# Interleaving the mixer's stages across column blocks, and issuing the cache copies at 16 places, in a two-layer hybrid decoder on eight cores

## The chip, the cores and the metric

The kernel runs on all 8 cores of one Trainium2 chip. Each core computes one prompt sequence (2048 tokens) and four of the 32 sample tokens with its own caches; no data passes between cores. The time is that of the slowest core, in device microseconds, and the profile is of the slowest core.

## The reference

Two layers, each a mixer and a SwiGLU feed-forward network (FFN), on a residual stream of width 1024:

```python
h = rmsnorm(x, norm1_g[l])
proj = h @ w_in                                  # 1024 -> 9 pieces of 256
a_val, a_gate, q, k, v, c_x, c_b, c_c, d_u = jnp.split(proj, 9, axis=-1)
ga = a_val * sigmoid(a_gate)                     # A: causal depthwise conv, 31 taps, LayerNorm, silu
ya = silu(layernorm(depthwise_causal_conv(ap, conv_a_w) + conv_a_b, ln_a_g, ln_a_b))
ob = dilated_attn_prompt(q, k, v)                # B: 4 heads, (window, dilation) = (128,1), (512,4), (2048,16)
yc = c_b * depthwise_causal_conv(c_c * c_x, w3)  # C: 3 taps
yd = (multi_pool(d_u) @ pool_w) * pool_scale     # D: causal means over 2, 4, 8, 16 positions
x = x + concatenate([ya, ob, yc, yd]) @ w_out
x = x + swiglu(rmsnorm(x, norm2_g[l]), w_gu[l], w_down[l])
```

A final RMSNorm gives the result. Besides, the sample tokens' window caches (K and V: 2 layers x 4 sequences x 2048 rows x 256 values for each core) and three small states are returned shifted by one row, with the new row at the end.

## The kernel before, in words

A core's program consists of a prologue (loads, transposes of the input into the feature-major residual `XT`), `mixer_layer(0)`, `ffn_layer(0)`, `mixer_layer(1)`, `ffn_layer(1)` and an epilogue (final norm). Each of these is a block of its own: the engines meet at its end. Inside a block each engine has one list of instructions in the order in which the Python code emits them. Waits are found from named keys (`reads`, `writes`); an instruction without keys waits for nothing. DMAs issued with `eng="pool"` are in GpSimd's list, all others in that of the sync engine (SP).

**Weights.** All weights come in pieces of 1 MB (1024 rows of 1 KB), in a fixed list made by `build_pieces`. `next_piece` returns piece i, and on the way emits the cast (ScalarE, f32 to bf16) of piece i+1 from the staging buffer `WSTG` (2 slots) to `WBF` (3 slots), and the DMAs of the pieces up to i+2. The casts stand in ScalarE's list between the evacuations of PSUM.

**Mixer.** The 2048 columns are worked on in four blocks b of 512 (the four sample columns ride along with block 3). For each block:
- `emit_norm1`: squares on ScalarE, sum by matmul, and eight products on VectorE into `Hq`. It is emitted for block b+1 behind the attention of block b.
- nine input pieces in the order of `W_IN_ORDER`: 4 (V), 3 (K), 2 (q), 0 and 1 (value and gate of A), 5, 7, 6 (C), 8 (D). V is stored to memory and read back in other row orders through one buffer `VSTG`, five times, each time cast by VectorE (`V2`, then four parts of `V3`). All these DMAs stand in SP's list ahead of the next weight.
- `_mixer_D(part=0)`, running sums on VectorE, and `part=1`, two matmuls.
- four times `_attention_head`: 24 small jobs of mask and QK matmuls, exp on ScalarE, PV and denominator matmuls. Behind each head a quarter of the 62 VectorE instructions of the 31-tap convolution (`_convA_ops`, result `YA`) is emitted as `mid_ops`.
- `_mixer_A_ln`: LayerNorm and silu of `YA` into `MIXq`.
- four output pieces: 8 projections from `MIXq`, each added to `XT` by VectorE.

In block 3 `_sample_mix` and `_state_outputs` follow the LayerNorm. PSUM has eight buffers, four of them rotating in the mixer.

**Cache copies.** `_cache_copies` emits 16 copies of 2 MB (memory to memory, `ks<-ck`, `vs<-cv`) and 24 small ones into GpSimd's list at the start of the first mixer.

**FFN.** Five norms, then groups of up to three pairs of pieces (gate, up) and their down pieces; no weight waits for another engine's DMA there.

Of the kernel before, what the change touches and what calls it, by code (L numbers as in the profile page):

```python
# [12 lines left out]
T = 2048  # L13
NS = 4
TT = T + NS
D = 1024
# [6 lines left out]
W_IN_ORDER = (4, 3, 2, 0, 1, 5, 7, 6, 8)  # L23
FF_GROUPS = ((0, 1, 2), (3, 4, 5), (6, 7, 8), (9, 10))
NSTG = 2
NRING = 3
CAST_ENG = "act"


class Prog:  # L30
# [131 lines left out]
class Kern:  # L162
# [97 lines left out]
    def build_pieces(self):  # L260
        pcs = []
        for l in range(2):
            wi = self.w_in[l].rearrange("(k p) n -> p k n", p=128)
            wo = self.w_out[l].rearrange("(k p) n -> p k n", p=128)
            wg = self.w_gu[l].rearrange("(k p) n -> p k n", p=128)
            for b in range(4):
                for j in W_IN_ORDER:
                    pcs.append(("in", wi[:, :, 256 * j:256 * j + 256], None))
                for j in range(4):
                    pcs.append(("out", wo[:, :, 256 * j:256 * j + 256], None))  # L270
            for gi, grp in enumerate(FF_GROUPS):
                for p in grp:
                    pcs.append(("g", wg[:, :, 256 * p:256 * p + 256], None))
                    pcs.append(("u", wg[:, :, FF + 256 * p:FF + 256 * p + 256], None))
                for li, p in enumerate(grp):
                    src = self.w_down[l][256 * p:256 * p + 256, :].rearrange("(c q) n -> q c n", q=128)
                    pcs.append(("d", src, (gi % 2, li)))
        self.pieces = pcs
        self.pc_issued = 0
        self.pc_cast = 0  # L280
        self.pc_next = 0
        self.WD = None
# [86 lines left out]
            P.emit()  # L369

    def _cache_copies(self):
        if True:
            for l in range(2):
                for n in range(NS):
                    for src, dst in ((self.ck, self.ks), (self.cv, self.vs)):
                        self.dma("cpy", dst[l, n, 0:2047, :].rearrange("r c -> (r c)"),
                                 src[l, n, 1:2048, :].rearrange("r c -> (r c)"), eng="pool", is_out=True)
                    self.dma("cpy", self.aso[l, n, 0:29, :].rearrange("r c -> (r c)"),
                             self.sa[l, n, 1:30, :].rearrange("r c -> (r c)"), eng="pool", is_out=True)
                    self.dma("cpy", self.cso[l, n, 0:1, :].rearrange("r c -> (r c)"),  # L380
                             self.sc[l, n, 1:2, :].rearrange("r c -> (r c)"), eng="pool", is_out=True)
                    self.dma("cpy", self.pso[l, n, 0:14, :].rearrange("r c -> (r c)"),
                             self.spl[l, n, 1:15, :].rearrange("r c -> (r c)"), eng="pool", is_out=True)

    def _prologue_rest(self, XS, XSS, STA, STC, STP):
        P = self.P
# [98 lines left out]
    def _mixer_body(self, l, B):  # L485
        P = self.P
        Hq, MIXq, QTq, KT, V1, V2, V3 = B["Hq"], B["MIXq"], B["QTq"], B["KT"], B["V1"], B["V2"], B["V3"]
        GAq, CPq, PPq, SQ, RS, YA, MU, RSTD, T1 = (B[k] for k in ("GAq", "CPq", "PPq", "SQ", "RS", "YA",
                                                                "MU", "RSTD", "T1"))
# [7 lines left out]
        self.memset("pool", QTq[:, :, :], 0.0, writes=[f"QTq.{h_}" for h_ in range(4)])  # L497
        self.memset("pool", KT[:, :, :], 0.0, writes=["KT.i"])
        self.memset("pool", V3[:, :, :], 0.0, writes=["V3.i"])
        kvst_i = 0  # L500
        import os
        dbg = os.environ.get("KDBG", "9.9").split(".")
        dbg_b, dbg_l = int(dbg[0]), int(dbg[1])
        dbg_np = int(dbg[2]) if len(dbg) > 2 else 99
        for b in range(4):
            if b > dbg_b:
                break
            lvl = dbg_l if b == dbg_b else 9
            smp = (b == 3)
            ncol = 516 if smp else 512  # L510
            c0 = 512 * b
            def emit_norm1(bb):
                self.rmsnorm_cols(76, l, (lambda k: Hq[:, k, 0:512],), "Hq", 512 * bb, 512, bb, SQ, RS)
                if bb == 3:
                    self.rmsnorm_cols(76, l, (lambda k: Hq[:, k, 512:516],), "HqS", T, NS, 4, SQ, RS)
            if b == 0 or dbg_b < 9:
                emit_norm1(b)
            hreads = [f"Hq.{k}" for k in range(8)]
            hsreads = [f"HqS.{k}" for k in range(8)]
            if lvl < 2:  # L520
                break

            def proj_fm(W, wkey, c, evac, evac_s=None):
                pi = self.nps()
                for k in range(8):
                    self.mm(PSB[pi][:, 0:512], W[:, k, c * 128:(c + 1) * 128], Hq[:, k, 0:512], start=(k == 0),
                            stop=(k == 7), reads=[wkey] + hreads, writes=[f"ps{pi}"], sig=(k == 7))
                evac(PSB[pi][:, 0:512], f"ps{pi}")
                if smp and evac_s is not None:
                    pi = self.nps()  # L530
                    for k in range(8):
                        self.mm(PSB[pi][:, 0:NS], W[:, k, c * 128:(c + 1) * 128], Hq[:, k, 512:516], start=(k == 0),
                                stop=(k == 7), reads=[wkey] + hsreads, writes=[f"ps{pi}"], sig=(k == 7))
                    evac_s(PSB[pi][:, 0:NS], f"ps{pi}")

            for jn, j in enumerate(W_IN_ORDER):
                if jn >= dbg_np and lvl < 9:
                    break
                W, wkey = self.next_piece()
                if j in (3, 4):  # L540
                    dst = self.kp if j == 3 else self.vp
# [115 lines left out]
                                                             writes=["SPT.new"])))  # L657
                if j == 8:
                    self._mixer_D(l, b, B, part=0)
            if lvl < 3:  # L660
                break
            conv_ops = self._convA_ops(l, B)
            self._mixer_D(l, b, B, part=1)
            ptc = [0]
            nq_ = (len(conv_ops) + 3) // 4
            for h in range(4):
                self._attention_head(l, b, B, h, ptc, conv_ops[h * nq_:(h + 1) * nq_])
            if b < 3 and dbg_b >= 9:
                emit_norm1(b + 1)
            self._mixer_A_ln(l, B)  # L670
            if lvl < 4:
                break
            if smp:
                self._sample_mix(l, B)
                self._state_outputs(l, B)
# [9 lines left out]
            for j in range(4):  # L685
                W, wkey = self.next_piece()
                for c in range(2):
                    oc = 2 * j + c
                    pi = self.nps()
                    for k in range(8):  # L690
                        self.mm(PSB[pi][:, 0:512], W[:, k, c * 128:(c + 1) * 128], MIXq[:, k, 0:512], start=(k == 0),
                                stop=(k == 7), reads=[wkey] + mreads, writes=[f"ps{pi}"], sig=(k == 7))
                    self.tt("dve", self.XT[:, oc, c0:c0 + 512], PSB[pi][:, 0:512], self.XT[:, oc, c0:c0 + 512], ALU.add,
                            reads=[f"ps{pi}", f"XT.{oc}.{b}"], writes=[f"XT.{oc}.{b}"])
                    if smp:
                        pi = self.nps()
                        for k in range(8):
                            self.mm(PSB[pi][:, 0:NS], W[:, k, c * 128:(c + 1) * 128], MIXq[:, k, 512:516],
                                    start=(k == 0), stop=(k == 7), reads=[wkey] + msreads, writes=[f"ps{pi}"],
                                    sig=(k == 7))  # L700
                        self.tt("dve", self.XT[:, oc, T:TT], PSB[pi][:, 0:NS], self.XT[:, oc, T:TT], ALU.add,
                                reads=[f"ps{pi}", f"XT.{oc}.4"], writes=[f"XT.{oc}.4"])

    def _ln_silu(self, l, n, ya_fn, sq_fn, out_fn, yakeys, outkeys, MU, RSTD, T1, sqkeys=("CC.0", "CC.1")):
        PSB = self.PSB
# [253 lines left out]
    def ffn_layer(self, l):  # L959
        P = self.P  # L960
        PSB = self.PSB
        with ExitStack() as es:
# [3 lines left out]
            SQ = P.sb(f"SQ2_{l}", [128, 2, 512], BF16, es)  # L966
            RS = P.sb(f"RS2_{l}", [128, 512], F32, es)
# [4 lines left out]
                self.rmsnorm_cols(84, l, (lambda k, c0=c0, n=n: H2[:, k, c0:c0 + n],), f"H2.{t}", c0, n, t, SQ, RS)  # L972
            sgi = 0
            for gi, grp in enumerate(FF_GROUPS):
                for li, p in enumerate(grp):
                    Wg, gk = self.next_piece()
                    Wu, uk = self.next_piece()
# [18 lines left out]
                for li, p in enumerate(grp):  # L996
                    _, k_ = self.next_piece()
# [16 lines left out]
    def epilogue(self):  # L1014
        P = self.P
        PSB = self.PSB
        with ExitStack() as es:
            self.nps_n = 6
            FG = P.sb("FG", [128, D], F32, es)
            YO = P.sb("YO", [128, 2, D], F32, es)  # L1020
            JK = P.sb("JK", [128, 512], F32, es)
# [2 lines left out]
            for a in range(17):  # L1024
# [5 lines left out]
                for kk in range(2):  # L1030
                    pi = self.nps()
                    pis.append(pi)
                    for j in range(4):
                        k = 4 * kk + j
# [12 lines left out]
                dst = self.yp[col:col + 128, :] if a < 16 else self.ys[:, :]  # L1047
# [130 lines left out]
```

How the kernel before makes its waits and increments, by code:

```python
                def body(handle):  # L147
                    for waits, fn, inc in lists[e]:
                        for s, v in waits:
                            handle.wait_ge(sem[s], v)
                        if fn is not None:
                            ins = fn(handle)
                            if inc is not None:
                                ins.then_inc(sem[inc[0]], inc[1])
```

## Time and profile before

| | |
|---|---|
| median of 3 runs | 2987.61 us (2986.67 to 3191.61) |
| profiled execution | 2979.36 us, span 2977.8 us (core 7) |
| spans of the eight cores | 2959.3 to 2977.8 us, clock 0.78 to 0.79 |
| TensorE matmul busy | 2155.9 us, 72% |
| VectorE busy | 1140.4 us, 38% |
| ScalarE busy | 985.4 us, 33% |
| GpSimd busy | 37.3 us, 1% |
| memory read, written | 236.92 MB, 50.83 MB |

Busy shares are means over stages that differ; the rows below are read stage by stage. Times of the rows are us from the start of the span.

### The profile page before, as it was taken

The page shows a single profiled execution, that of the slowest core. Times are in us where ns is not written, and L with a number is a line of the kernel's source. Part 1 is how long each engine was busy: PE and PEld are TensorE (multiplying, and loading weights), DVE is VectorE, ACT ScalarE, POOL GpSimd, SP SyncE. Part 2 cuts the span into 40 slices and gives each one's busy share as a digit, 9 for nine tenths or more (in the row PEclk, how much of TensorE's full clock was granted, in tenths as well). Part 3 has the DMA queues.
Part 4 walks back from the last instruction along what each step waited for, and adds up shares of the span by engine and source line. Part 5 has one row for each costly group of instructions (what it writes and reads, how often), then busy time and mean ns, then how long its engine had stood idle before and what let it go on. Part 6 is the DMA issues. An engine that isn't in the chain of part 4 may idle for free. (4 is left out here: it accounts for less than half of the span.)

```text
span 2977.8 us, 38120 instructions; the slowest of 8 cores (2959.3 to 2977.8 us)
## 1 busy us (share of the span) xinstructions
PE 2155.9 (72%) x12284; PEld 1124.1 (38%) x12284; DVE 1140.4 (38%) x2044; ACT 985.4 (33%) x1886; POOL 37.3 (1%) x51
## 2 busy tenths in 40 slices
PE   5002676867768379999996776858677479999996
PEld 4001333524335324444443343525344324444444
DVE  2000553626446341323324553627345342322326
ACT  2000444443434152131222444444444153121224
POOL 1200000000000000000001000000000000000000
PEclk9555658677776569999998767677776579999996
DMA  5997405042240121231201314051240122220203
GB/s 159 163 173 151 138 29 184 1 148 65 69 140 1 33 99 57 71 114 43 99 29 59 125 61 152 1 156 57 75 135 1 53 79 86 71 99 29 100 15 121
DMA packets 186295, 256.31 MB, mean 86 GB/s; under 512 B 6640, under 2 KB 173422, under 8 KB 185590
## 3 DMA queue, kind: packets, MB, share of 16 engines
q1 hardware_dynamic: 184566, 219.97, 22.8%
q0 software_dynamic: 1536, 33.90, 6.6%
q8 instruction: 105, 1.72, 0.2%
q14 instruction: 88, 0.72, 0.1%
HBM read 236.92 MB, written 50.83 MB: 97 GB/s over the span
## 5 line engine op out<-in xcount | busy, mean ns | idle before, releaser
L173 PE MATMUL psb<-H,WBF 128*128 128x512 bf16 (+1 forms) x3520 | 635.6, 338 | 11.4 <-ACT WBF L191 11.4
L191 ACT ACTIVATE WBF<-WSTG 128x2048 bf16<-128x2048 f32 x148 | 280.8, 1906 | 469.2 <-DMA WSTG<-w_in 367.5
L173 PEld LDWEIGHTS psb<-H,WBF 128*128 128x128 bf16 x3520 | 293.9, 98 | 352.6 <-issue 27.0
L205 DVE SCALAR_TENSOR_TENSOR YA<-GAq,PRM,YA 128x512 f32<-128x512 f32 x480 | 360.3, 751 | 49.4 <-DVE YA L205 1.8
L173 PE MATMUL psb<-Hq,WBF 128*128 128x512 bf16 (+1 forms) x1312 | 251.1, 346 | 171.8 <-ACT WBF L191 119.5
L173 PE MATMUL psb<-ACTG,WD 128*128 128x512 bf16 (+1 forms) x1760 | 324.9, 342 | 20.6 <-ACT WD L191 20.6
L195 DVE TENSOR_TENSOR XT<-psb,XT 128x512 f32<-128x512 f32 (+1 forms) x400 | 226.6, 584 | 265.1 <-PE psb L173 259.1
L187 ACT ACTIVATE SG<-psb 128x512 f32<-128x512 f32 (+1 forms) x220 | 112.5, 511 | 647.7 <-PE psb L173 647.7
L195 DVE TENSOR_TENSOR ACTG<-psb,SG 128x512 bf16<-128x512 f32 (+1 forms) x220 | 124.8, 584 | 512.1 <-PE psb L173 449.8
L187 ACT ACTIVATE PT<-psb 128x32 bf16<-128x32 f32 (+2 forms) x768 | 191.1, 253 | 301.7 <-PE psb L173 301.3
L173 PE MATMUL psb<-PT,V 128*64 128x32 bf16 (+1 forms) x984 | 241.0, 266 | 59.8 <-ACT PT L187 44.6
L173 PE MATMUL psb<-PT,ONESB 128*64 128x32 bf16 (+1 forms) x984 | 248.5, 274 | 0.0
L173 PEld LDWEIGHTS psb<-Hq,WBF 128*128 128x128 bf16 x1312 | 110.0, 100 | 311.4 <-issue 207.5
L173 PEld LDWEIGHTS psb<-ACTG,WD 128*128 128x128 bf16 x1760 | 148.2, 98 | 196.8 <-issue 38.8
L173 PE MATMUL psb<-QTq,KT 128*128 128x32 bf16 (+1 forms) x984 | 219.4, 266 | 0.0
L173 PE MATMUL psb<-WBF,Hq 128*128 128x256 bf16 (+1 forms) x544 | 71.4, 297 | 200.7 <-ACT KVST L191 147.0
L173 PE MATMUL psb<-MSK,IDB 128*128 128x32 bf16 (+2 forms) x768 | 192.7, 252 | 0.0
L173 PE MATMUL psb<-MIXq,WBF 128*128 128x512 bf16 (+1 forms) x640 | 134.1, 371 | 63.7 <-ACT MIXq L187 63.6
L173 PEld LDWEIGHTS psb<-PT,V 128*64 128x64 bf16 x984 | 125.3, 130 | 143.4 <-issue 111.7
L173 PEld LDWEIGHTS psb<-PT,ONESB 128*64 128x64 bf16 x984 | 140.4, 143 | 0.0
L173 PEld LDWEIGHTS psb<-QTq,KT 128*128 128x128 bf16 x984 | 134.5, 137 | 11.4 <-issue 1.5
L173 PEld LDWEIGHTS psb<-WBF,Hq 128*128 128x128 bf16 (+1 forms) x544 | 56.6, 105 | 215.7 <-issue 203.5
(168 smaller groups left out, 1427.2 us busy)
## 6 DMA issues: line engine op xcount, KB each, us to landing
WSTG<-w_in SPq DMA_DIRECT2D x72, 1024.0 KB, 6.4
WSTG<-w_gu SPq DMA_DIRECT2D x44, 1024.0 KB, 5.3
WSTG<-w_out SPq DMA_DIRECT2D x32, 1024.0 KB, 5.2
WSTG<-w_down SPq DMA_DIRECT2D x22, 1024.0 KB, 5.6
ks<-ck POOLq DMA_DIRECT2D x8, 2047.0 KB, 108.6
vs<-cv POOLq DMA_DIRECT2D x8, 2047.0 KB, 117.2
XS<-xp SPq DMA_DIRECT2D x16, 512.0 KB, 3.6
yp<-YO SPq DMA_DIRECT2D x16, 512.0 KB, 2.6
```

The lines of the kernel that those rows point to most:

```text
L173: return self.P.op("pe", lambda h: h.matmul(out, lhsT=lhsT, rhs=rhs, start=start, stop=stop, skip_group_check=sgc), reads, writes, sig)
L187: return self.P.op("act", lambda h: h.activation(out=out, in_=in_, func=func, **kw), reads, writes)
L191: return self.P.op("act", lambda h: h.activation(out=out, in_=in_, func=AF.Copy), reads, writes)
L195: return self.P.op(eng, lambda h: h.tensor_tensor(out=out, in0=in0, in1=in1, op=op), reads, writes)
L205: return self.P.op("dve", lambda h: h.scalar_tensor_tensor(out=out, in0=in0, scalar=scalar, in1=in1, op0=op0, op1=op1), reads, writes)
```

## The change

The mixer's block loop is cut into four stages, emitted in the order of `MIXER_SCHEDULE`: A (norm, pieces 4, 3, 2), B (attention), C (pieces 0, 1, 5, 7, 6, 8 and the first part of D's sums), D (what is left of the convolution, second part of the pooling, LayerNorm, output projection). A of block b+1 is emitted ahead of D of block b. The list of weight pieces follows the same order. The convolution's instructions go to a list `pend`, which is drained a few at a time, behind each projection of `proj_fm`, behind the norm and behind heads, and wholly at the start of D. The cache copies go to a list as well, small ones first: 24 are emitted at the start of the first mixer, then one at every stage A and one at every FFN group.

```diff
+MIXER_SCHEDULE = (("A", 0), ("B", 0), ("C", 0), ("A", 1), ("D", 0), ("B", 1), ("C", 1), ("A", 2), ("D", 1), ("B", 2),
+                  ("C", 2), ("A", 3), ("D", 2), ("B", 3), ("C", 3), ("D", 3))
...
+        self.copy_q = small + big
+        self.issue_copies(len(small))
+
+    def issue_copies(self, n):
+        for _ in range(min(n, len(self.copy_q))):
+            dst, src = self.copy_q.pop(0)
+            self.dma("cpy", dst, src, eng="pool", is_out=True)
...
+        def drain_conv(n):
+            for _ in range(min(n, len(pend))):
+                pend.pop(0)()
...
+                drain_conv(3)
...
+                if j == 1:
+                    pend.extend(self._convA_ops(l, B))
+
+        def stage_A(b):
+            self.issue_copies(1)
+            emit_norm1(b)
+            drain_conv(6)
+            do_pieces(b, (4, 3, 2))
+
+        def stage_B(b):
+            ptc = [0]
+            for h in range(4):
+                self._attention_head(l, b, B, h, ptc, [])
+                drain_conv(4)
+
+        def stage_C(b):
+            do_pieces(b, (0, 1, 5, 7, 6, 8))
+
+        def stage_D(b):
+            smp = (b == 3)
+            c0 = 512 * b
+            drain_conv(999)
             self._mixer_D(l, b, B, part=1)
-            ptc = [0]
-            nq_ = (len(conv_ops) + 3) // 4
-            for h in range(4):
-                self._attention_head(l, b, B, h, ptc, conv_ops[h * nq_:(h + 1) * nq_])
-            if b < 3 and dbg_b >= 9:
-                emit_norm1(b + 1)
             self._mixer_A_ln(l, B)
...
+        for (st, b) in MIXER_SCHEDULE:
+            {"A": stage_A, "B": stage_B, "C": stage_C, "D": stage_D}[st](b)
...
             for gi, grp in enumerate(FF_GROUPS):
+                self.issue_copies(1)
```

## Rows read from the trace of the kernel before

**Rows 1.** The page: busy tenths of the span in 40 slices.
```profile
PE   5002676867768379999996776858677479999996
...
DMA  5997405042240121231201314051240122220203
```

**Rows 2.** DMA from 60 to 300 us (packets, MB, share; landing).
```profile
q0 software_dynamic: 1536, 33.90, 81.5%
q1 hardware_dynamic: 3984, 4.59, 8.2%
...
WSTG<-w_in SPq DMA_DIRECT2D x3, 1024.0 KB, 165.0
```

**Rows 3.** Timeline (start, duration, engine): block 0's Hq, piece 0's cast.
```profile
71.34 5.39 DVE L205 SCALAR_TENSOR_TENSOR Hq<-XT,PRM,RS 128x512 bf16<-128x512 f32 x8 [9.06 <-ACT RS L187]
...
306.29 1.91 ACT L191 ACTIVATE WBF<-WSTG 128x2048 bf16<-128x2048 f32 x1 [14.87 <-DMA WSTG<-w_in]
```

**Rows 4.** Timeline of the sync engine's queue.
```profile
453.83 2.64 SPq L218 DMA_DIRECT2D vp<-KVST  x4
458.04 14.68 SPq L218 DMA_DIRECT2D VSTG<-vp  x5
472.82 0.39 SPq L218 DMA_DIRECT2D WSTG<-w_in  x1
...
626.96 3.22 SPq L218 DMA_DIRECT2D vp<-KVST  x4
...
1610.42 3.52 SPq L218 DMA_DIRECT2D vp<-KVST  x4
```

**Rows 5.** Timeline of ScalarE, block 1.
```profile
479.28 1.91 ACT L191 ACTIVATE WBF<-WSTG 128x2048 bf16<-128x2048 f32 x1 [16.05 <-DMA WSTG<-w_in]
...
516.20 1.28 ACT L187 ACT_TABLE_LOAD   x1 [8.76 <-PE psb L173]
...
585.24 0.59 ACT L187 ACTIVATE T<-psb 64x512 f32<-64x512 f32 x1 [0.58 <-PE psb L173]
...
607.82 0.81 ACT L187 ACTIVATE MIXq<-T,PRM 128x512 bf16<-128x512 f32 x1 [1.69 <-DVE GAq L192]
```

**Rows 6.** Timeline of VectorE, block 1.
```profile
475.00 0.68 DVE L192 CAST V<-VSTG 32x1024 bf16<-32x1024 f32 x1 [2.68 <-DMA VSTG<-vp]
...
493.37 0.69 DVE L195 TENSOR_TENSOR GAq<-GAq,T 128x512 f32<-128x512 f32 x1 [0.79 <-ACT T L187]
497.27 0.69 DVE L195 TENSOR_TENSOR CPq<-psb,CPq 128x512 f32<-128x512 f32 x1 [3.21 <-PE psb L173]
...
503.10 1.28 DVE L195 TENSOR_TENSOR MIXq<-psb,CC 128x512 bf16<-128x512 f32 x2
507.05 0.71 DVE L195 TENSOR_TENSOR SA__0<-PPq 128x526 f32<-128x526 f32 x1 [2.66 <-ACT PPq L191]
...
514.99 1.56 DVE L199 TENSOR_SCALAR MIXq<-psb,PRM 128x512 bf16<-128x512 f32 x2
...
553.00 13.58 DVE L205 SCALAR_TENSOR_TENSOR YA<-GAq,PRM,YA 128x512 f32<-128x512 f32 x16
...
599.60 0.69 DVE L195 TENSOR_TENSOR RSTD<-MU 128x512 f32<-128x512 f32 x1
```

**Rows 7.** VectorE's costliest group, block 1 (busy, mean, idle).
```profile
L205 DVE SCALAR_TENSOR_TENSOR YA<-GAq,PRM,YA 128x512 f32<-128x512 f32 x60 | 45.0, 751 | 6.4 <-DVE YA L205 0.5
```

**Rows 8.** Timeline of GpSimd: a small copy, memsets.
```profile
63.68 0.49 POOL L218 DMA_DIRECT2D aso<-sa  x1
...
82.02 1.82 POOL L215 MEMSET QTq<- 128x2048 bf16 x1
...
87.21 3.53 POOL L215 MEMSET V<- 128x4096 bf16 x1
...
1598.70 3.51 POOL L215 MEMSET V<- 128x4096 bf16 x1
```

**Rows 9.** Timeline of ScalarE, FFN 0.
```profile
1131.04 3.71 ACT L191 ACTIVATE WBF<-WSTG 128x2048 bf16<-128x2048 f32 x2
```

More of the change, by code:

```diff
@@ L265, in build_pieces @@
             wg = self.w_gu[l].rearrange("(k p) n -> p k n", p=128)
-            for b in range(4):
-                for j in W_IN_ORDER:
+            for (st, b) in MIXER_SCHEDULE:
+                js = {"A": (4, 3, 2), "C": (0, 1, 5, 7, 6, 8)}.get(st, ())
+                for j in js:
                     pcs.append(("in", wi[:, :, 256 * j:256 * j + 256], None))
-                for j in range(4):
-                    pcs.append(("out", wo[:, :, 256 * j:256 * j + 256], None))
+                if st == "D":
+                    for j in range(4):
+                        pcs.append(("out", wo[:, :, 256 * j:256 * j + 256], None))
             for gi, grp in enumerate(FF_GROUPS):
@@ L371, in _cache_copies @@
     def _cache_copies(self):
[L372 to L383, printed above, removed]
+        big, small = [], []
+        for l in range(2):
+            for n in range(NS):
+                for src, dst in ((self.ck, self.ks), (self.cv, self.vs)):
+                    big.append((dst[l, n, 0:2047, :].rearrange("r c -> (r c)"),
+                                src[l, n, 1:2048, :].rearrange("r c -> (r c)")))
+                small.append((self.aso[l, n, 0:29, :].rearrange("r c -> (r c)"),
+                              self.sa[l, n, 1:30, :].rearrange("r c -> (r c)")))
+                small.append((self.cso[l, n, 0:1, :].rearrange("r c -> (r c)"),
+                              self.sc[l, n, 1:2, :].rearrange("r c -> (r c)")))
+                small.append((self.pso[l, n, 0:14, :].rearrange("r c -> (r c)"),
+                              self.spl[l, n, 1:15, :].rearrange("r c -> (r c)")))
+        self.copy_q = small + big
[4 more added lines that the diff above has]
+            self.dma("cpy", dst, src, eng="pool", is_out=True)
     def _prologue_rest(self, XS, XSS, STA, STC, STP):
@@ L499, in _mixer_body, with emit_norm1, do_pieces @@
         self.memset("pool", V3[:, :, :], 0.0, writes=["V3.i"])
+        import os
         kvst_i = 0
[L501 to L508, printed above, removed]
+        pend = []
+        def drain_conv(n):
+            for _ in range(min(n, len(pend))):
+                pend.pop(0)()
+        def emit_norm1(bb):
+            self.rmsnorm_cols(76, l, (lambda k: Hq[:, k, 0:512],), "Hq", 512 * bb, 512, bb, SQ, RS)
+            if bb == 3:
+                self.rmsnorm_cols(76, l, (lambda k: Hq[:, k, 512:516],), "HqS", T, NS, 4, SQ, RS)
+        hreads = [f"Hq.{k}" for k in range(8)]
+        hsreads = [f"HqS.{k}" for k in range(8)]
+        def do_pieces(b, js):
+            nonlocal kvst_i
             smp = (b == 3)
-            ncol = 516 if smp else 512
             c0 = 512 * b
[L512 to L521, printed above, removed]
             def proj_fm(W, wkey, c, evac, evac_s=None):
@@ L534, in proj_fm @@
                     evac_s(PSB[pi][:, 0:NS], f"ps{pi}")
-            for jn, j in enumerate(W_IN_ORDER):
-                if jn >= dbg_np and lvl < 9:
-                    break
+                drain_conv(3)
+            for j in js:
                 W, wkey = self.next_piece()
@@ L659, in _mixer_body @@
                     self._mixer_D(l, b, B, part=0)
-            if lvl < 3:
-                break
-            conv_ops = self._convA_ops(l, B)
-            self._mixer_D(l, b, B, part=1)
-            ptc = [0]
-            nq_ = (len(conv_ops) + 3) // 4
-            for h in range(4):
-                self._attention_head(l, b, B, h, ptc, conv_ops[h * nq_:(h + 1) * nq_])
-            if b < 3 and dbg_b >= 9:
-                emit_norm1(b + 1)
+                if j == 1:
[16 more added lines that the diff above has]
+            drain_conv(999)
+            self._mixer_D(l, b, B, part=1)
             self._mixer_A_ln(l, B)
-            if lvl < 4:
-                break
             if smp:
@@ L702, in _mixer_body @@
                                 reads=[f"ps{pi}", f"XT.{oc}.4"], writes=[f"XT.{oc}.4"])
+        for (st, b) in MIXER_SCHEDULE:
+            {"A": stage_A, "B": stage_B, "C": stage_C, "D": stage_D}[st](b)
     def _ln_silu(self, l, n, ya_fn, sq_fn, out_fn, yakeys, outkeys, MU, RSTD, T1, sqkeys=("CC.0", "CC.1")):
@@ L1018, in epilogue @@
             self.nps_n = 6
+            self.issue_copies(999)
             FG = P.sb("FG", [128, D], F32, es)
```

## The prediction

> **What bounds the kernel now.** I read the page in slices first. TensorE is idle in slices 2 and 3 while the DMA engines are nine tenths busy [rows 1]: that stretch is the cache copies. By kind of queue, 33.90 MB went in 1536 packets on the software queue (22 KB each), against 3984 packets for 4.59 MB (1.2 KB each) on the queue with the weights, and three 1 MB weight tiles took 165 us (median) to land [rows 2]. The order of ScalarE's casts gives the price. Block 0's Hq is ready at 76.7, so TensorE starts on V at 76.9; piece 0 (the first of the last six projections) is cast at 306.29, and work on it starts at 308.2 [rows 3]. In block 1 the same way, from V's first matmul to piece 0, is 28.9 us (below). The copies therefore cost 308.2 - (76.9 + 28.9) = 202 us, once.
>
> The rest is read by block. V's matmuls begin about 1.5 us before the first store of V (453.83, next block 626.96: period 173.1) [rows 4]. The reload of V through VSTG holds the sync queue from 458.04, and the next weight is issued only at 472.82, behind it [rows 4]; it is cast at 479.28, so piece 0 starts at 481.2 [rows 5]. Then six pieces and the pooling sums lead to the attention at 516.2, and head 3 ends at 585.24 [rows 5, 6]. Norm of the next block and the LayerNorm end at 608.6 [rows 5], and the output projection ends where the next V starts, 625.5. So a block is 28.9 + 35.0 + 69.0 + 23.4 + 16.9 = 173.2 us. VectorE's largest work, the 31-tap convolution (60 long taps and 2 first ones a block, 45.0 us at 751 ns [rows 7]; with the gap between dependent ones 13.58/16 = 0.85 us each [rows 6]), lies wholly **inside the attention**, where TensorE and ScalarE pass small tiles to each other and need VectorE once a head. It costs nothing today.
>
> **The copies, part by part.** 24 small copies go out at once and one large one at each of 16 places. But a copy carries no dependency, and POOL has nothing else to wait for inside a stage: it runs through its list until the barrier at the stage's end. So the 16 are not spread: four large ones (8.38 MB) leave together near the start of each of the four stages (mixer 0, FFN 0, mixer 1, FFN 1). Their rate is that of before: 33.90 MB between 62.6 and about 275 (half busy slices from there on) is 160 GB/s, so each burst lasts 52 us.
> - Mixer 0: small copies 24 x 0.49 = 12 us from 62.6, then the three memsets of 8.7 us (82.02 to 90.7 before) [rows 8], so the burst lasts from 83 to 136. V (76.9) and K come through ahead of it. The VSTG load (5.7 us behind V, so 82.6) meets it. In block 1 it is there 9.4 us behind V, which would be 86; now some 138. Cost 52 us.
> - Mixer 1: memsets end at 1602.2 [rows 8], burst to 1655. The first store of V is at 1610.42 [rows 4], so the load would be there at 1618. Cost 38 us.
> - The FFNs: a burst from 1062 to 1115. Five norms run first without any DMA, two weights are cast and a third is staged; the next cast waits for TensorE and comes at 1131.04 [rows 9]. Hidden, with 16 us to spare. Cost 0, at most 10 each.
> Copies: -202 + 52 + 38 = **-112 us** (bounds -60, if a starved 1 MB tile needs another 25 us after each burst, and -150, if the load slips in between).
>
> A rule of the Trainium skill bears on this. The row shows weights in packets of 1.2 KB beside copies of 22 KB, and tiles that took 165 us. "DMA: Bandwidth & Descriptors", section Queues, rings and completion order, says that an engine alternates between queues packet by packet, a packet being some 9 to 17 descriptors. With packets that full a 1 MB tile (64 rows of 1 KB per engine) would be through after some five turns of the copies, about 12 us by an estimate from that page, and the bursts would cost next to nothing (some 3050 us in all). The trace speaks for one row at a time: 64 turns at 2.3 us is about 150 us, which is what is seen.
>
> **The schedule.** Stage A (norm, V, K, q) of the next block now goes ahead of stage D (convolution's rest, LayerNorm, output projection) of this one; attention (B) directly follows A; C holds the other six pieces. The taps are queued when piece 1 is done and drained thus: 3 behind each of the 8 projections of pieces 5, 7, 6, 8 (24), 6 behind the next norm, 3 behind each of K's and q's four projections (12), the last 20 all at once in D. For the last block 38 are left in D. B drains too, but D comes ahead of the next B and has emptied the list: **no tap runs in an attention any more**. VectorE works in order, so this is the walk that counts, from the end of an attention (t = 0):
> - C: gate product done at 11 (before 494.1 - 481.2 = 12.9 [rows 5, 6]; 2 less, since two tiles are staged now). Then 24 taps x 0.85 = 20.4, C's own work 497.27 to 504.4 = 7.1, pooling sums 507.05 to 515.0 = 7.9 [rows 6]: 46.4. TensorE is done with C at about 23 and waits. The next norm's squares fit beside it, but its eight Hq products (5.4 [rows 3]) stand behind: 51.8. V starts.
> - A to D: six taps go ahead of the V casts and fit before the load lands. The last V3 cast is 475.7 - 452.3 = 23.4 behind V [rows 6], on the chain of loads; VectorE has nothing else ahead of it in its queue and idles there. Then 12 + 20 taps x 0.85 = 27.2: 50.6 from V. The late weight behind VSTG (28.9) is hidden by that now.
> - D: LayerNorm 2.6 + 9.0 (599.60 to 608.6 [rows 5, 6]); the 2.6 are squares, mean matmul and copy, which today lie beside the Hq products, so 5.3 at most. Output projection 16.9, then attention 69 and its table load 1: 70.
> Period 51.8 + 50.6 + 11.6 + 16.9 + 70 = 200.9, against 173.2: **+27.7**, three times a layer. The pooling stall ahead of the attention (8.3) is gone from there and stands in the 51.8.
>
> A whole layer, S being the sample part, which is the same: before 4 x (28.9 + 35 + 69) + 3 x (23.4 + 16.9) + 11.6 + 16.9 + S = 681 + S. After: to the first attention 28.9 + 3.6 (q's evacuation behind the cast, table), 70, then 3 x 200.9, then the last D: 46.4 + 38 x 0.85 = 78.7 with no norm, 11.6 and 16.9: 812 + S. **+131 a layer, +262 in all.** Bounds: the taps at 0.75 us and half of the 20 in each D found beside other work leave +190; colder TensorE after waits of 28 and 27 us, and the sample column's small VectorE operations mixed with the taps, could make it +310. A change in the norm's PSUM wait is free: its buffer is evacuated at about 27, its scaling waits until 46 anyway.
>
> Sum on the profiled execution: 2979.4 + 262 - 112 = 3130. It lies 0.3% below the median of the runs shown, 2987.6, so I say **3138 us**, 5% slower.
>
> **Rivals.**
> - *The taps fit (the other side).* Outside the attention VectorE now idles for 17 us ahead of the gate product (475.7 to 493.4), some 14 among the VSTG loads (458.04 to 475.7, less five casts of 0.68), 8 for the norm (585.9 to 599.6, less 5.4) and, with eight additions of 0.69 each in 16.9 us, 11 in the output projection [rows 3 to 6]: 50 us, nearly the 53 of the taps. Should taps fill all of it, the period stays 173 and only the copies tell: 2979 - 112 = 2867, or 2875 on the median. It decides from the point at which D's taps end before q is evacuated (32 after V; I have 50.6). For it: total idle time. Against: the taps stand behind the casts in one queue and can't move ahead. 0.11.
> - *The drains cover more.* If half of the excess is hidden (period 187), 3130 - 131 = 3000, 3007 on the median. 0.08.
> - *The bursts cost nothing*, because weights slip in or the copies are paced after all: 3130 - 90 = 3040, on the median 3048. 0.09.
> - *It is worse*: bursts reach into the FFNs and TensorE stays slow, above 3205. 0.06.
> - My forecast, 3060 to 3205: 0.66.
>
> **How the numbers follow.** Within 2%, about what a measurement here can tell from no change, is 2928 to 3047. The first rival is faster, 0.11. The second and half of the third fall within 2%: 0.12. Slower: 0.77. The range reaches from the third rival's low side to the sum of the high bounds, 3035 to 3205; outside it stand the first rival, part of the second, and the last.
>
> **What would show it.** In the profile after: YA's taps absent from the attentions, and in D some 20 in a row (38 in the last) with TensorE idle; VectorE behind TensorE at the end of C; a TensorE wait for Hq products of about 28 us once a block; V's first stores some 201 us apart; four groups of large copies within 2 us at each stage's start, DMA busy for 52 us behind each, and the two FFNs unchanged in length. I am wrong if taps are found in the attentions, if copies leave apart from each other, or if TensorE's longest wait is for a weight.

## The result and the profile after

The changed kernel takes 3135.04 us (median; 3131.49 us the fastest), the kernel before 2986.65 us in the same comparison. The ratio is **1.0504, 95% interval [1.049, 1.0519]**: 5% slower. The forecast was 3138 us. In some executions of either kernel the cores of one die have a lower granted clock and take longer; ratios are of the other executions.

The page of the changed kernel, first the span, then the slices and the large copies (KB each, median us to landing):

```profile
span 3133.6 us, 38106 instructions; the slowest of 8 cores (3112.3 to 3133.6 us)
...
PE   5284682854923799999937548276394369999996
...
DMA  5713222123011822212161331212212072221202
...
ks<-ck POOLq DMA_DIRECT2D x8, 2047.0 KB, 30.3
vs<-cv POOLq DMA_DIRECT2D x8, 2047.0 KB, 41.7
```

Against [rows 1], of the idle stretch in slices 2 and 3 only slice 2 is left, at two tenths, and a copy lands in 30 to 42 us (median). In its place the mixers are longer, and TensorE falls to two to four tenths several times in each.

GpSimd's list, timeline:

```profile
79.31 3.53 POOL L217 MEMSET V<- 128x4096 bf16 x1
82.77 0.52 POOL L220 DMA_DIRECT2D ks<-ck  x1
...
84.25 0.49 POOL L220 DMA_DIRECT2D vs<-cv  x1
1038.18 0.49 POOL L220 DMA_DIRECT2D ks<-ck  x1 [953.45 <-POOLq L147]
...
1578.05 0.49 POOL L220 DMA_DIRECT2D ks<-ck  x1
...
2542.52 0.49 POOL L220 DMA_DIRECT2D ks<-ck  x1 [962.54 <-POOLq L147]
```

These are the copies. Behind the memsets four leave within 2 us, and the same again at 1038, 1578 and 2543, a stage's start each time. Nothing spreads them. What the first four meet is seen in ScalarE's timeline (a tile of K) and the sync engine's (the reloads of block 0):

```profile
121.92 0.38 ACT L193 ACTIVATE KVST<-psb 128x256 f32<-128x256 f32 x1 [35.90 <-DMA vp<-KVST]
```

```profile
121.87 25.25 SPq L220 DMA_DIRECT2D VSTG<-vp  x5
```

One of V's four stores takes 38.5 us to land. Until then ScalarE can't move the last tile of K into the buffer that it holds, and the reload of V isn't issued.

VectorE's timeline in the changed kernel, the first reload of block 0, then a whole period from the end of attention 1 (431.8) to the end of attention 2 (636.2); it answers to [rows 6]:

```profile
136.19 0.69 DVE L194 CAST V<-VSTG 128x1024 bf16<-128x1024 f32 x1 [52.56 <-DMA VSTG<-vp]
...
442.10 0.69 DVE L197 TENSOR_TENSOR GAq<-GAq,T 128x512 f32<-128x512 f32 x1 [8.17 <-ACT T L189]
...
470.57 0.70 DVE L197 TENSOR_TENSOR SA__0<-PPq 128x526 f32<-128x526 f32 x1
...
478.51 5.39 DVE L207 SCALAR_TENSOR_TENSOR Hq<-XT,PRM,RS 128x512 bf16<-128x512 f32 x8
483.82 5.02 DVE L207 SCALAR_TENSOR_TENSOR YA<-GAq,PRM,YA 128x512 f32<-128x512 f32 x6
...
496.48 0.69 DVE L194 CAST V<-VSTG 128x1024 bf16<-128x1024 f32 x1 [6.09 <-DMA VSTG<-vp]
...
511.59 0.68 DVE L194 CAST V<-VSTG 32x1024 bf16<-32x1024 f32 x1 [2.81 <-DMA VSTG<-vp]
...
513.62 25.56 DVE L207 SCALAR_TENSOR_TENSOR YA<-GAq,PRM,YA 128x512 f32<-128x512 f32 x30
...
568.16 0.69 DVE L197 TENSOR_TENSOR XT<-psb,XT 128x512 f32<-128x512 f32 x1 [1.04 <-PE psb L175]
...
637.69 0.69 DVE L197 TENSOR_TENSOR MIXq<-psb,T 64x512 bf16<-64x512 f32 x1 [16.52 <-ACT T L189]
```

In order: the gate product (its second half ends at 444.3, 12.5 behind the attention's end); then taps among C's own work up to the pooling sums at 470.57; Hq, done at 483.9, 52.1 from the end of the attention; six taps; the reload's casts, the last ending at 512.27, with waits before each; then 32 taps in a row until 539.2 (the first two not shown); LayerNorm (not shown); and the last addition to XT, ending at 568.9. From there to 637.69, the whole attention, there is not one tap, where the kernel before has all of them [rows 6, 7].

TensorE's waits in the same period (who waited for whom: us in total, times, longest):

```profile
PE psb L175 <- DVE YA L207: 37.0, 2, 18.6
PE psb L175 <- DVE Hq L207: 18.3, 1, 18.3
```

The largest waits are for the two halves of the convolution: 18.6 and 18.4 us. Hq follows with 18.3 (the prediction said about 28: from the end of C's matmuls at 457.9 to V's first at 484.1 it is 26.2, but the sums of the norm's squares stand between). The wait for weights, 17.2 us in block 1 before, is down to 2.7 (not shown). By stretches (us and instructions of PE, PEld, DVE, ACT, POOL; clock, DMA share, GB/s):

```profile
463.00:484.00 21.00, 2.20 (x4) 0.42 (x4) 19.18 (x29) 6.14 (x8) 0.00 (x0) 0.50 0.01 2
484.00:495.00 11.00, 10.95 (x75) 8.22 (x76) 5.29 (x10) 4.95 (x10) 0.00 (x0) 0.83 0.26 68
...
512.00:540.00 28.00, 2.71 (x3) 1.00 (x4) 24.84 (x35) 5.42 (x7) 0.00 (x0) 0.50 0.36 117
...
569.00:638.00 69.00, 61.72 (x479) 40.73 (x480) 2.36 (x4) 30.13 (x106) 0.00 (x0) 0.73 0.01 1
```

VectorE is 19.2 of 21 us busy at the end of C and 24.8 of 28 in the drain, TensorE 2.2 and 2.7; in the attention it is the other way, 61.7 against 2.4 of 69. The work is complementary, and the new order puts it one behind the other. V's first stores of blocks 2 and 3, in the sync engine's queue (answers to [rows 4]):

```profile
486.53 3.89 SPq L220 DMA_DIRECT2D vp<-KVST  x4
492.78 16.40 SPq L220 DMA_DIRECT2D VSTG<-vp  x5
...
691.67 3.61 SPq L220 DMA_DIRECT2D vp<-KVST  x4
```

The period is 205.1 us, against 173.1 in [rows 4].

### The profile page after: what moved, and what is told of

The parts are those of the page before. It is cut to its first block and busy times, and to the rows that moved or that the text cites. A ratio compares the mean times of both kernels' runs of the same rounds, so it can differ in the third digit from the quotient of the medians.

```text
span 3133.6 us, 38106 instructions; the slowest of 8 cores (3112.3 to 3133.6 us)
## 1 busy us (share of the span) xinstructions
PE 2172.8 (69%) x12284; PEld 1126.9 (36%) x12284; DVE 1136.9 (36%) x2044; ACT 993.1 (32%) x1892; POOL 37.1 (1%) x51
## 3 DMA queue, kind: packets, MB, share of 16 engines
q0 software_dynamic: 1536, 33.90, 5.8%
## 5 line engine op out<-in xcount | busy, mean ns | idle before, releaser
L175 PE MATMUL psb<-Hq,WBF 128*128 128x512 bf16 (+1 forms) x1312 | 261.1, 355 | 94.6 <-ACT KVST L193 67.5
L197 DVE TENSOR_TENSOR MIXq<-psb,T 64x512 bf16<-64x512 f32 x32 | 21.9, 683 | 552.0 <-ACT T L189 519.7
L175 PE MATMUL psb<-YA,CST 128*128 128x512 f32 x32 | 30.8, 1064 | 247.2 <-DVE YA L207 191.6
L175 PE MATMUL psb<-WBF,Hq 128*128 128x256 bf16 (+1 forms) x544 | 80.1, 320 | 155.7 <-DVE Hq L207 118.2
```

What stands on the lines that cost most here:

```text
L175: return self.P.op("pe", lambda h: h.matmul(out, lhsT=lhsT, rhs=rhs, start=start, stop=stop, skip_group_check=sgc), reads, writes, sig)
L197: return self.P.op(eng, lambda h: h.tensor_tensor(out=out, in0=in0, in1=in1, op=op), reads, writes)
```

## Experiments

My theory has two independent parts. The stage order costs 262 us, since all taps stand outside the attention and, in VectorE's one queue, behind Hq and the reload's casts. The copies give back 202 us and cost two bursts of 52 and 38. Rivals: the interleaving itself costs, the bursts are free, or the late weight or a slower TensorE binds. Ratios are to the kernel before in the same comparison; us in brackets are the ratio times 2987.

### The two halves by themselves

schedule_only has the new order with the old `_cache_copies`, which issues all 40 at once; copies_only has the old loop with the new list:

```diff
-        self.copy_q = small + big
-        self.issue_copies(len(small))
+        if True:
+            for l in range(2):
+                for n in range(NS):
...
+        self.copy_q = []
 
     def issue_copies(self, n):
...
+        pass
```
```diff
...
+        self.copy_q = small + big
+        self.issue_copies(len(small))
...
+            self.issue_copies(1)
             if b == 0 or dbg_b < 9:
                 emit_norm1(b)
...
             for gi, grp in enumerate(FF_GROUPS):
+                self.issue_copies(1)
```

> The new stage order with the 40 copies all emitted at the start of the first mixer, as before. My theory: the two parts of the change add up, since block 0 has no taps pending when the copies stall it. The stage order costs 131 us a layer, 262 in all, and the copies cost their old 202: 2987 + 262 = 3249 us. Rival one, that the four bursts of the changed kernel cost nothing: then that kernel's 3135 holds no burst, and this one is 3135 + 202 = 3337. Rival two, that the stage order alone is neutral and the copies are the loss: 2987.

> The old block loop with the new list of copies: 24 small ones at the start, one large one at each block's norm and at each FFN group. My theory: they leave four at a time at the start of each of the four stages and cost 52 + 38 us in the two mixers, nothing in the FFNs: 2987 - 202 + 90 = 2875 us. Rival, bursts cost nothing: 2785. Rival, bursts also delay the FFN weights: 2895 or more, with the FFNs longer than before by 10 us each.

Measured: schedule_only **1.0874 [1.0847, 1.09]** (3248), copies_only **0.9633 [0.9614, 0.9652]** (2877). Together +0.0507, the whole change +0.0504: they add up. Both rivals for schedule_only fall (3337 and 2987), and copies_only is neither 2785 nor 2895. VectorE's timeline of schedule_only, the first reload of block 0:

```profile
290.13 0.69 DVE L194 CAST V<-VSTG 128x1024 bf16<-128x1024 f32 x1 [80.11 <-DMA VSTG<-vp]
```

That reload comes at 290.1; in the changed kernel at 136.2. With no copies in the way it would come at some 86 (9.4 behind V, as in block 1 before), so by this estimate the price of the copies is 204 in the one and 50 in the other.

### Copies that do wait

```diff
-            self.dma("cpy", dst, src, eng="pool", is_out=True)
+            tok = self.P.dma("cpy", lambda h, dst=dst, src=src: h.dma_start(out=dst, in_=src), eng="pool",
+                             extra=[("c_act", self.P.cnt["c_act"])])
+            self.out_toks.append(tok)
```

> The changed kernel, each copy now waiting until ScalarE has finished what was emitted ahead of it, so that a copy really leaves at its stage A or FFN group. My theory: a copy of 2 MB by itself lasts 13 us and lies beside the wait for VectorE at the end of C, or in an FFN, where DMA is two tenths busy; only the first copy of each mixer can meet the VSTG loads, for 10 us or less. The 88 us of the two bursts come back: 3135 - 88 + (0 to 20) = 3045 to 3065 us. Rival, the bursts cost nothing: 3135. Rival, paced copies hit the weights of the other blocks: 16 x 13 us less what is hidden, 3135 or more.

Measured: **1.0262 [1.0242, 1.0282]** (3065), 72 us less than the changed kernel and at the upper end of what I expected. The first reload of block 0 in VectorE's timeline:

```profile
104.60 0.69 DVE L194 CAST V<-VSTG 128x1024 bf16<-128x1024 f32 x1 [18.80 <-DMA VSTG<-vp]
```

Of the 50 us 18 are left: the first copy still leaves beside V's stores, one of which takes 15.2 us to land. In mixer 1 the whole 38 are back (V's first stores of blocks 0 and 1 are 152 us apart, 193 before pacing). The rivals, 3135 and more, fall. So the bursts cost some 90 us (72 and the 18 left; by copies_only 202 - 110 = 92), and they exist because no copy has a reason to wait.

The same pacing in the old loop, with two copies in each attention:

```diff
             for h in range(4):
+                if h < 2:
+                    self.issue_copies(1)
                 self._attention_head(l, b, B, h, ptc, conv_ops[h * nq_:(h + 1) * nq_])
```

> The old block loop; the 16 large copies are emitted two in each attention, ahead of heads 0 and 1, each waiting until ScalarE has finished what was emitted ahead of it. My theory: DMA is 1% busy during an attention of 69 us, two copies need 26 us there, and the whole cost of the copies is gone: 2987 - 202 = 2785 us, up to 10 more. Rival, traffic of this kind slows the attention itself (its operands are in on-chip memory): an attention would grow above 69 us, and the time stay above 2800.

Measured: **0.9364 [0.9346, 0.9382]** (2797), so 190 of the 202 us are back. Beside the copies the attentions are hardly longer: three heads (the first to the fourth product of an attention) take 50.0 to 52.6 us, and 48.8 to 52.5 before. Most of the 12 us that are left lies in mixer 1 (785.3 us from V's first store to the first FFN weight, 773.8 before); its cause is open.

### The taps

In two kernels all but taps 0 and 1 of the convolution are left out (4 VectorE instructions a block in place of 62), in the new order and in the old:

```diff
-            for k in range(1, 31):
+            for k in range(1, 2):
```

> The changed kernel with 2 of the 31 taps of the convolution left out of no stage but computed alone: taps 0 and 1, so 4 VectorE instructions a block in place of 62; the output is not the reference's. My theory: the taps are what the new order exposes. From the end of an attention, C now ends on TensorE (23), pooling sums 34, Hq 39; D starts when q is evacuated, 31 after V; LayerNorm 11.6, output projection 16.9, attention 70: a period of 169 in place of 201, and 45 less in each last block. 3135 - 6 x 32 - 2 x 45 = 2853 us. Rival, something else of the order binds (norm on the path, weights behind the VSTG loads, colder TensorE): 3000 us or more.

> The kernel before with only taps 0 and 1 of the convolution computed (4 VectorE instructions a block in place of 62), so its output is not the reference's. My theory: in the old order the taps lie wholly inside the attention and cost nothing: 2987 us, within 15. Rival: they cost part of their 53 us a block there too, for instance by delaying each head's last product: 2950 or less.

Measured: two_taps **0.952 [0.9473, 0.9566]** (2844), so 294 us go with the taps (280 to 308 by the interval). two_taps_old **1.0 [0.999, 1.001]**: in the old order the same instructions are worth nothing, to within 3 us. That is the main result: the same 464 VectorE instructions (58 in each of eight blocks) are free in one place and cost 294 us in the other. VectorE's timeline of two_taps, one period, and a line of ScalarE's:

```profile
427.39 0.71 DVE L197 TENSOR_TENSOR SA__0<-PPq 128x526 f32<-128x526 f32 x1 [2.95 <-ACT PPq L193]
...
437.40 5.39 DVE L207 SCALAR_TENSOR_TENSOR Hq<-XT,PRM,RS 128x512 bf16<-128x512 f32 x8 [2.10 <-ACT RS L189]
...
482.39 0.69 DVE L197 TENSOR_TENSOR RSTD<-MU 128x512 f32<-128x512 f32 x1 [9.62 <-ACT MU L193]
```

```profile
474.70 1.91 ACT L193 ACTIVATE WBF<-WSTG 128x2048 bf16<-128x2048 f32 x1 [17.97 <-DMA WSTG<-w_out]
```

The pooling sums now begin 26 behind the end of the attention (401.5) and not 39, and what D waits for is q's evacuation in ScalarE's list: LayerNorm's first product stands 9.6 us for ScalarE's copy. That evacuation stands in turn behind the cast of the weight that is issued behind the reloads, for which ScalarE waits 18 us. So with the taps gone the late weight binds, as one of the rivals had it, but at 2844 us and not at 3000 or more; the 294 us are what the taps cost beyond that limit.

Is it the drain's place or the order? 16 taps moved ahead of the reload's casts:

```diff
+                        drain_conv(4)
                         s0 = (4 * b) % 8
                         self.cp("dve", V2[:, s0:s0 + 4, :], ...)
...
                         for qd in range(4):
                             self.dma("ld_vs", VSTG[32 * b:32 * b + 32, :], ...)
+                            drain_conv(3)
                             self.cp("dve", V3[32 * b:32 * b + 32, ...], ...)
```

> The changed kernel with 16 of the taps of each block moved ahead: 4 emitted ahead of the V2 cast and 3 ahead of each of the four V3 casts, where VectorE waits for the reload of V. Same work. My theory: taps are late only because they stand behind those casts in one queue; in the waits of 2.5 to 5 us they cost nothing, so D's taps end 12.5 us earlier in six of the eight blocks (the last D of a layer has no loads ahead of it): 3135 - 75 = 3060 us. Rival, the loads are delayed by the taps as much as those gain: 3135. Rival, D waits for something else: 3135 as well.

Measured: **1.0217 [1.018, 1.0253]** (3052), 86 us less for a move of instructions within one queue, where 75 was expected (the interval gives 75 to 97; the profiled spans, 3133.6 and 3058.2, differ by 75); the rivals at 3135 fall.

```profile
487.27 0.69 DVE L194 CAST V<-VSTG 128x1024 bf16<-128x1024 f32 x1 [2.49 <-DMA VSTG<-vp]
487.88 2.46 DVE L207 SCALAR_TENSOR_TENSOR YA<-GAq,PRM,YA 128x512 f32<-128x512 f32 x3
490.53 0.68 DVE L194 CAST V<-VSTG 32x1024 bf16<-32x1024 f32 x1 [0.19 <-DMA VSTG<-vp]
...
502.64 0.68 DVE L194 CAST V<-VSTG 32x1024 bf16<-32x1024 f32 x1 [0.29 <-DMA VSTG<-vp]
503.36 13.58 DVE L207 SCALAR_TENSOR_TENSOR YA<-GAq,PRM,YA 128x512 f32<-128x512 f32 x16
```

The waits ahead of three of the four V3 casts have shrunk to 0.3 us or less (2.2 is left at one, not shown), filled by three taps each, and D's drain is 16 taps and not 32.

Then the schedule of blocks one behind the other, with the drains as they are:

```diff
-MIXER_SCHEDULE = (("A", 0), ("B", 0), ("C", 0), ("A", 1), ("D", 0), ...
+MIXER_SCHEDULE = tuple((st, b) for b in range(4) for st in "ABCD")
```

> The changed kernel with the schedule A, B, C, D of one block and then the next, so that only the drains differ from an ordinary block loop; weights in the matching order. My theory: the place of the taps costs all, and the interleaving itself gives something back. C ends with 24 taps at 46.4, then 38 taps stand in each D (78.7), LayerNorm and output projection 28.5, norm 13.4, V to q 32, attention 69: a period of 221 in place of 201, so 3135 + 6 x 20 = 3255 us. Rival, the interleaving is what costs: 3100 or less.

Measured: **1.0938 [1.0922, 1.0954]** (3267). All of D's 38 taps now stand in one row:

```profile
277.53 5.89 DVE L206 SCALAR_TENSOR_TENSOR YA<-GAq,PRM,YA 128x512 f32<-128x512 f32 x7
283.34 0.54 DVE L202 TENSOR_SCALAR YA<-GAq,PRM 128x512 f32<-128x512 f32 x1
283.99 25.56 DVE L206 SCALAR_TENSOR_TENSOR YA<-GAq,PRM,YA 128x512 f32<-128x512 f32 x30
```

So the interleaving itself gives back 130 us; part of it is that 18 of the 38 taps then stand beside the next block's norm and projections. It is the removal of the taps from the attention that costs, and the rival that blamed the order is wrong in sign. copies_only, with the same copies, also has its blocks one behind the other, but its taps in the attentions: it is 390 us faster than blocks_in_turn (0.9633 against 1.0938), though the order within a block differs as well. The direct counter-test, the new order with the taps put back into the attentions, was not run.

### The weight behind the reloads

The loads `ld_vs` issued with `eng="pool"`, in the new order and in the old one with paced copies:

```diff
-                        self.dma("ld_vs", VSTG..., writes=["VSTG"])
+                        self.dma("ld_vs", VSTG..., writes=["VSTG"], eng="pool")
```

> The changed kernel with the five reloads of V per block issued from GpSimd's list, so that no weight stands behind them on the sync engine. My theory: in the new order the late weight is hidden by VectorE (q is evacuated 31 after V, D's taps end at 50.6), except in the first block of each layer, where the attention follows q at once: 0 to 25 us gained, 3110 to 3135. Rival, the late weight binds in every block as it did before: 8 x 13, 3030 us.

> The old block loop with two paced copies in each attention (old_order_paced), and the reloads of V issued from GpSimd's list. My theory: there the late weight binds in every block (ScalarE waits 16 us for it, then the rest of the pieces follows), so 8 x 12 = 100 us come off 2795: 2695 us, if V3's casts are through before the attention needs them. Rival, the pieces are bound by DMA, shared between reloads and weights: a gain of 30 us or less.

Measured: loads_off_sync **1.0412 [1.0379, 1.0446]** (3110), 27 us less (17 by the profiled spans) and at the edge of what I expected, but not for my reason. GpSimd's timeline:

```profile
82.38 0.52 POOL L220 DMA_DIRECT2D ks<-ck  x1
...
126.77 0.49 POOL L220 DMA_DIRECT2D VSTG<-vp  x1 [5.98 <-DVE V L194]
127.25 0.50 POOL L220 DMA_DIRECT2D vs<-cv  x1
...
277.38 0.50 POOL L220 DMA_DIRECT2D ks<-ck  x1
```

The edit also paces the copies: the reloads wait for V's stores and for the casts, and in GpSimd's list each later copy of a mixer stands behind them. With that V's first stores of blocks 0 and 1 are 166 us (mixer 0) and 151 us (mixer 1) apart, as in paced_copies (168 and 152), where the changed kernel has 202 and 193. The other periods are 7 to 11 us longer (215 to 217, not 205 to 209): in block 2 the reloads end 35.9 us behind V and not 28.2. The gain is the difference of the two, and this run puts no price on the late weight. That the weight is hidden in the new order rests on the changed kernel's own trace, where TensorE waits 2.7 us for weights in a period.

old_order_loads_off **0.9249 [0.9224, 0.9274]** (2763), only 34 us less than old_order_paced where I had said 100. **This was a miss**, and the rival's 30 us or less lies within the noise of it. VectorE's timeline of it, and a line of ScalarE's:

```profile
267.52 0.69 DVE L192 CAST V<-VSTG 128x1024 bf16<-128x1024 f32 x1 [10.89 <-DMA VSTG<-vp]
...
289.01 0.68 DVE L192 CAST V<-VSTG 32x1024 bf16<-32x1024 f32 x1 [3.32 <-DMA VSTG<-vp]
289.73 0.69 DVE L195 TENSOR_TENSOR GAq<-GAq,T 128x512 f32<-128x512 f32 x1
```

```profile
278.59 0.60 ACT L187 ACTIVATE T<-psb 128x512 f32<-128x512 f32 x1
```

V's matmuls begin at 251.9. The weights now arrive earlier, but the reloads take longer, and their last cast moves to 38 behind V (23 before). Whether they are slowed by the weights beside them, as the rival has it, or by being issued from GpSimd was not separated. The gate product stands right behind that cast in VectorE's queue: its operand is ready at 279.2, but it comes at 289.7, 38 behind V; in the kernel before it was 40 (491.9 - 452.3). It is the same fault as the taps': a ready instruction behind a cast that waits for DMA. So the casts went to GpSimd as well:

```diff
-                        self.cp("dve", V2[...], ...)      # and V3
+                        self.cp("pool", V2[...], ...)
```

> The kernel old_order_loads_off with the casts of the reloaded V made by GpSimd too, so that nothing on VectorE waits for a reload. There the gate product stood behind the last V3 cast, 38 us after V. My theory: it now comes at about 27, 14 earlier than in the kernel before; 8 x 11 = 90 us off, so 0.925 - 0.030 = 0.895 of the time before, 2675 us. Rival, GpSimd casts so slowly that V3 is late for the attention: no gain, or a loss beyond 2765.

Measured: **0.8923 [0.8905, 0.894]** (2665), 97 us less than old_order_loads_off. GpSimd's timeline (the last cast of block 1), then VectorE's:

```profile
286.79 1.03 POOL L192 CAST V<-VSTG 32x1024 bf16<-32x1024 f32 x1 [6.10 <-DMA VSTG<-vp]
```

```profile
273.05 0.69 DVE L195 TENSOR_TENSOR GAq<-GAq,T 128x512 f32<-128x512 f32 x1 [22.86 <-ACT T L187]
```

A cast takes 1.03 us there (0.69 on VectorE), the last ends at 287.8, with the attention still ahead, and the gate product comes at 273.0, 28 behind V. This kernel beats the one before by 10.8% and the changed one by 15%.

## Why the prediction was right

- **The old price of the copies, 202 us.** Held: schedule_only carries it unchanged, and old_order_paced is 190 us faster than before.
- **The copies don't spread; bursts of 52 us.** Held in time and size. First reload of block 0: said 138, measured 136.2. Mixer 1: said 38; V's first stores of blocks 0 and 1 are 192.7 us apart in the changed kernel and 152 to 155 without a burst, so 38 to 41. The sum of -112 measured as -110 (copies_only). The way there was wrong in one step. I had V and K come through ahead of the burst and the reload meet it; in fact V's own stores and a tile of K meet it, and the reload is issued at 121.87 and not at 82.6 (in mixer 1 at 1629.2, when a store of V has landed after 42.0 us, at the burst's end). The cost is that of the burst either way.
- **FFN bursts hidden.** Held: from the first FFN weight of layer 0 to its last is as long as before. The second FFN is 5 us longer, but it is 2 to 4 us longer in schedule_only and paced_copies too, which have no burst there.
- **The packet rule of the Trainium skill** ("DMA: Bandwidth & Descriptors", Queues, rings and completion order), by which 9 to 17 descriptors go through in a turn and the bursts would be nearly free: the 90 us of the bursts speak against it here, with 1.2 KB a packet on the one queue and 22 KB on the other, if the profile's packets are the page's. The measurement decides. My own count of one row in a turn isn't shown either: the 22 KB are a mean that takes in the small copies, and the large ones go in packets of 44 KB (8.38 MB in 192 packets in the first burst). At the 160 GB/s of the burst, 10 for each of 16 engines, such a packet lasts 4.4 us, and 64 of them would be 280 us, where the slowest weight took 208. How many rows pass in a turn stays open.
- **The walk.** The gate product said at 11, measured 12.5; end of Hq 51.8, measured 52.1; LayerNorm and output projection 28.5, measured 29.7; attention and table load 70, measured 67.3 (568.9 to 636.2). The drain from V: said 50.6, measured 55.1, the largest error. The 32 taps took their 27; what was missing is in the reloads, which end 28.2 behind V and not 23.4. 3 of the 5 us are there before the first reload, which is issued 8.7 behind V's first matmul, where block 1 before had 5.7; the rest is in the reloads. TensorE comes out of 18 us of waiting at 0.50 of its clock and has 0.83 in the next 11 us, and V's 64 matmuls take 8.9 us and not 7.2. I had put a colder TensorE among the bounds and not into the sum.
- **A layer, +131.** Mixer 1 is 944.0 us from V's first store to the first FFN weight, before it was 773.8: 170, less the burst's 38 is 132. The 4 us too few in each period are made up by the kernel before, whose later blocks have periods of 177 to 185, not the 173 of the block that I read. So this term is right partly because two small errors of 12 us a layer cancel, which is luck.
- **The other side (taps fit in the idle time).** Wrong as said, but taps_among_loads shows what the idle time is worth once the taps can reach it: 86 us for moving 16 of 62.
- **The bounds.** The high ones add up to 2979 + 310 - 60 = 3229, not to the 3205 at which the range ends, and the range is given once from 3060 and once from 3035. The measured 3135 lies inside in each case.

## What to carry to other kernels

Long vector work that is free inside a stretch in which TensorE and ScalarE wait for each other was worth more there (some 290 us here) than the overlap of stages outside it (130 us); before moving such work, write down for each engine's queue what will stand ahead of it. An instruction that waits for DMA holds all that is ready behind it: put independent work ahead of it, or move it to an engine with nothing else to do. A DMA is not spread by being emitted at many places: it leaves when its queue reaches it, and needs a wait of its own to leave later.

## What the runs showed of the hardware

The same copies moved at two speeds. DMA of old_order_paced (packets, MB, share of 16 engines; KB each, median us to landing), then of the changed kernel from 80 to 140 us:

```profile
q0 software_dynamic: 1536, 33.90, 3.6%
...
ks<-ck POOLq DMA_DIRECT2D x8, 2047.0 KB, 11.8
vs<-cv POOLq DMA_DIRECT2D x8, 2047.0 KB, 8.2
```

```profile
q0 software_dynamic: 192, 8.38, 79.8%
```

Paced, a copy of 2 MB lands in 8 to 12 us (medians), about 180 to 255 GB/s, and the software queue takes 3.6% of 2795 us, 101 us; in bursts it took 5.8% of 3134 us, 182 us, for the same 33.90 MB. The first burst moves its 8.38 MB from 82.8 to 134.4, at some 160 GB/s. Beside such a burst one 128 KB store of V takes 38.5 us to land (42.0 in mixer 1), where the median is 1.7. What slows the longer rows of copies (all eight cores at once, the number in flight, their neighbours in the queues) was not tried and stays open.
